# Page scores of a decoder step: the rotated part in 64-row halves, results in two PSUM banks

## The edit

- The rotated keys are laid out so that pages 0 to 3 come to lie in rows 0 to 63 of the transposed chunks and pages 4 to 7 in rows 64 to 127, two pages in each half of a chunk. GpSimd's last two operations write in that order.
- The rotated part of the scores moves behind the latent part of all 8 pages, and uses 64 rows for each page in place of 128; pages i and 4 + i follow each other, so four matmuls in a row address the four 64x64 quarters of the array. The number of matmuls stays as it was.
- Scores of pages 0 to 3 go to bank 1, those of pages 4 to 7 to bank 4. One start flag for each bank and half stands at its first page.
- VectorE multiplies the scores in two operations, one for each bank, and signals after the first one too.
- Bank 1 is also the target of the second turned pair, so from the second group on the first page's keys go ahead of that pair, and the pair waits for VectorE's first multiplication. The row turning behind the last group waits for it as well.

```diff
--- before.py
+++ after.py
@@ -575,7 +575,11 @@
                         own(pool.memset(late[:, :, :, R:RW], 1.0))
                     kp = kpr[:, g, :].rearrange("p (j n) -> p j n", j=G)
                     rt = rtmp[:, 0, :].rearrange("p (j n) -> p j n", j=G)
-                    kr = krot[:, q, :].rearrange("p (j n) -> p j n", j=G)
+                    kr = krot[:, q, :].rearrange("p (c a n) -> p a c n", c=2, a=2)
+
+                    def by_twos(ap):
+                        return ap.rearrange("p (a c n) -> p a c n", a=2, c=2)
+
                     tab = slice(g * G, g * G + G)
 
                     pool.wait_ge(bulk_in[g], 32 + (n // NG + 1) * 2 * G * 16)
@@ -586,8 +590,8 @@
                         pool.wait_ge(s.rotT_ps, n - 1)
                     own(pool.tensor_tensor(rt[:, :, 0:HALF], kp[:, :, HALF:ROPE], sinp[:, tab, 0:HALF], ALU.mult))
                     own(pool.tensor_tensor(rt[:, :, HALF:ROPE], kp[:, :, 0:HALF], sinp[:, tab, HALF:ROPE], ALU.mult))
-                    own(pool.tensor_tensor(kr, kp, cosp[:, tab, :], ALU.mult))
-                    own(pool.tensor_tensor(kr, kr, rt, ALU.add))
+                    own(pool.tensor_tensor(kr, by_twos(kpr[:, g, :]), cosp[:, tab, :].rearrange("p (a c e) n -> p a c (e n)", a=2, c=2), ALU.mult))
+                    own(pool.tensor_tensor(kr, kr, by_twos(rtmp[:, 0, :]), ALU.add))
                     pool.tensor_tensor(rtmp[:, 1, :], kpr[:, g, :], kpr[:, g, :], ALU.mult).then_inc(s.kpe_rot, 1)
 
 
@@ -1330,9 +1334,14 @@
                     if n0 >= 2:
 
                         dve.wait_ge(s.ring_free, n0 - 1)
-                    own(tt(sg.rearrange("p (j n) -> p j n", n=DT), ps[:, 4, :].rearrange("p (j n) -> p j n", n=DT),
-                           per_head(pst[:, 7, :], P, G * H, DT), ALU.mult))
-                    tell(dve.tensor_reduce(pm, sg.rearrange("p (j n) -> p n j", n=P), X, ALU.max), s.pm_ready, n0)
+                    for c in range(2):
+                        ins = tt(sg[:, 256 * c:256 * c + 256].rearrange("p (j n) -> p j n", n=DT), ps[:, 1 + 3 * c, 0:256].rearrange("p (j n) -> p j n", n=DT),
+                               per_head(pst[:, 7, 32 * c:32 * c + 32], P, G * H // 2, DT), ALU.mult)
+                        if c == 0:
+                            tell(ins, s.pm_ready, 2 * n0)
+                        else:
+                            own(ins)
+                    tell(dve.tensor_reduce(pm, sg.rearrange("p (j n) -> p n j", n=P), X, ALU.max), s.pm_ready, 2 * n0 + 1)
 
                 def softmax(k, j):
 
@@ -1848,16 +1857,21 @@
                     pe.wait_ge(s.rotT_evac, n0 + 1)
                     if k == 0:
                         pe.wait_ge(s.qt_ready, L + 1)
+                    def out_of(j, half):
+                        o_ = 64 * (j % 4)
+                        return ps[half:half + 64, 1 if j < 4 else 4, o_:o_ + 64]
+
                     for j in range(G):
                         page = pcT(k * (G // 2) + j // 2)
-                        for c in range(3):
+                        for c in range(2):
                             for half in range(0, P, 64):
-                                so = ps[half:half + 64, 4, 64 * j:64 * j + 64]
-                                if c < 2:
-                                    o_ = (j % 2) * R + c * P + half
-                                    ins = mm(so, page[:, o_:o_ + 64], qt[:, c, 64 * b:64 * b + 64], start=c == 0, stop=False)
-                                else:
-                                    ins = mm(so, rotT[:, j // 4, half:half + 64], qrz[:, j % 4, 64 * b:64 * b + 64], start=False, stop=True)
+                                o_ = (j % 2) * R + c * P + half
+                                mm(out_of(j, half), page[:, o_:o_ + 64], qt[:, c, 64 * b:64 * b + 64], start=j % 4 == 0 and c == 0, stop=False)
+                    for i in range(4):
+                        for j in (i, 4 + i):
+                            w, r = slice(64 * (j // 4), 64 * (j // 4) + 64), 2 * (j // 4) + j % 2
+                            for half in range(0, P, 64):
+                                ins = mm(out_of(j, half), rotT[w, (j // 2) % 2, half:half + 64], qrz[w, r, 64 * b:64 * b + 64], start=False, stop=i == 3)
                     ins.then_inc(s.ps_ps, 1)
 
                 def values(k):
@@ -1872,7 +1886,7 @@
                     ins.then_inc(s.ring_free, 1)
 
                 def maxima_T(k):
-                    pe.wait_ge(s.pm_ready, L * DB * NG + k + 1)
+                    pe.wait_ge(s.pm_ready, 2 * (L * DB * NG + k) + 2)
                     tp(ps[:, 7, 256:384], pm, ident[:]).then_inc(s.pmT_ps, 1)
 
                 def maxima_over(k):
@@ -1888,8 +1902,10 @@
                     for j in range(G):
                         sample_step(k, j)
                         if j % 2 == 0 and j + 2 < G:
-                            if j:
+                            if j or k:
                                 keys(k, j)
+                                if j == 0:
+                                    pe.wait_ge(s.pm_ready, 2 * n0 - 1)
                                 turn_pair(k, j // 2 + 1)
                             else:
                                 turn_pair(k, 1)
@@ -1921,6 +1937,8 @@
                     if t:
                         pe.wait_ge(s.mT_evac, n)
                         pe.wait_ge(s.mT_evac_a, n)
+                    else:
+                        pe.wait_ge(s.pm_ready, 2 * (L + 1) * DB * NG - 1)
                     rows_T(m_rows[t % 2], tok(t), s.mT_ps)
 
                 def project_out(t, c, k0, k1):
```

## The program it belongs to

```python
def _mla_keys(c, kpe, pos, w_uk, g_k):
    k_nope = jnp.einsum('bpr,rhd->bphd', c, w_uk)
    kpe_h = jnp.broadcast_to(kpe[:, :, None, :], k_nope.shape[:3] + (ROPE_DIM,)).astype(k_nope.dtype)
    k = _rmsnorm(jnp.concatenate([k_nope, kpe_h], axis=-1), g_k)
    return _rope_tail(k, pos)          # rotates the last ROPE_DIM = 32 of 96

    def page_step(carry, inp):
        phys, j = inp
        c_blk = cache_ckv[layer, phys]           # 128 x 256
        kpe_blk = cache_kpe[layer, phys]         # 128 x 32
        pos = j * page + jnp.arange(page, dtype=jnp.int32)
        k = _mla_keys(c_blk, kpe_blk, pos, w_uk, g_k)
        sc = jnp.einsum('bthd,bphd->bhtp', q, k).astype(jnp.float32) * MLA_SCALE
        return _online_update(carry, sc, c_blk), None
```

## Where the time went without the edit

| what | value |
|---|---|
| time, median of 3 runs | 2985.49 us (2984.62 to 2989.36) |
| the profiled execution: time, span | 2980.95 us, 2979.2 us |
| PE busy over the span | 2917.3 us (98%), 20229 matmul instructions |
| PE weight loads busy | 1778.0 us (60%) |
| DVE, ACT, POOL busy | 53%, 35%, 11% |
| chain that ended last | PE 90%, DVE 6%, ACT 3%, issue 1% |
| mean granted clock of PE | 0.997 of full speed |
| 2300 to 2500 us (paged stage): PE, DVE, ACT busy | 199.77, 108.94, 84.56 us of 200 |

### One profiled run, no edit

The page is one execution under the profiler, slowest core; times in us unless marked ns, Lnnn a source line. Parts: engine busy times, 40 slices in busy tenths (PEclk is TensorE's granted clock), DMA queues, the critical chain, the costliest instruction groups (busy, mean ns, idle before and its releaser), DMA issues.

```text
span 2979.2 us, 55907 instructions
## 1 busy us (share of the span) xinstructions
PE 2917.3 (98%) x20229; PEld 1778.0 (60%) x20229; DVE 1584.9 (53%) x3545; ACT 1038.0 (35%) x2161; POOL 331.3 (11%) x467
## 2 busy tenths in 40 slices
PE   7999999999999999999999999999999999999999
PEld 4666667755555555555466667666555555555554
DVE  3566656555655555554146566565556555555531
ACT  1333333333444444442023333343243444444410
POOL 1110000001111111110010000000211111111100
PEclk9999999999999999999999999999999999999999
DMA  7000000014122222223520000000422222122322
GB/s 274 30 17 17 17 17 17 14 50 114 50 58 58 57 57 53 63 77 114 196 95 17 17 17 20 15 17 14 131 51 54 57 56 60 51 61 55 104 87 81
DMA packets 192165, 179.56 MB, mean 60 GB/s; under 512 B 93769, under 2 KB 171666, under 8 KB 189842
## 3 DMA queue, kind: packets, MB, share of 16 engines
q1 hardware_dynamic: 190144, 175.18, 19.2%
q10 hardware_dynamic: 1746, 0.81, 0.1%
HBM read 153.41 MB, written 22.50 MB: 59 GB/s over the span
## 4 chain that ended last, share of the span: by engine, by line
PE 90%; DVE 6%; ACT 3%; issue 1%; DMA 0%; POOL 0%; SPq 0%; DVEq 0%; ACTq 0%
PE ps L1842 30%; PE ps L1431 12%; PE ps L1935 7%; PE ps L1858 4%; PE ps L1829 4%; PE ps L1871 4%; PE ps L1664 4%; PE ps L1425 3%; PE ps L1686 2%; PE ps L1629 2%; PE ps L1442 2%; PE ps L1860 2%; PE ps L1437 2%; PE ps L1608 1%; PE ps L1636 1%
## 5 line engine op out<-in xcount | busy, mean ns | idle before, releaser
L1316 DVE TENSOR_REDUCE w_in<-w_in 128x8 f32<-128x512 f32 x512 | 351.3, 686 | 545.4 <-ACT w_in L817 542.1
L1842 PE MATMUL ps<-w_uk,region 128*128 128x512 f32 x1248 | 585.9, 597 | 0.8
L1431 PE MATMUL ps<-w_in,xT 128*128 128x256 f32 (+6 forms) x1360 | 380.2, 433 | 0.5 <-DVE xT L936 0.2
L817 ACT ACTIVATE w_in<-ps 128x512 f32<-128x512 f32 x512 | 305.7, 597 | 210.2 <-PE ps L1842 193.6
L1842 PE MATMUL ps<-w_uk,xT 128*128 128x512 f32 x800 | 376.5, 598 | 0.5
L1842 PEld LDWEIGHTS ps<-w_uk,region 128*128 128x128 f32 x1248 | 216.0, 191 | 190.4 <-issue 189.6
L1431 PEld LDWEIGHTS ps<-w_in,xT 128*128 128x128 f32 (+1 forms) x1360 | 247.6, 186 | 112.1 <-issue 69.3
L538 POOL TENSOR_TENSOR rs<-us,mhalf 128x1 f32<-128x1 f32 (+4 forms) x132 | 130.9, 991 | 1379.5 <-DVE us L974 740.2
L1842 PEld LDWEIGHTS ps<-w_uk,xT 128*128 128x128 f32 x800 | 138.8, 191 | 123.5 <-issue 123.5
L1829 PEld LDWEIGHTS ps<-ident,region 128*128 128x128 f32 x960 | 115.8, 141 | 110.5 <-issue 106.3
L796 ACT COPY region<-ps 128x512 f32<-128x512 f32 x156 | 91.3, 585 | 250.6 <-PE ps L1829 249.4
(11 more groups left out here) (401 smaller groups left out, 4072.0 us busy)
## 6 DMA issues: line engine op xcount, KB each, us to landing
region<-in_cache_ckv SPq DMA_DIRECT2D x480, 128.0 KB, 2.0
w_in<-in_w_in SPq DMA_DIRECT2D x16, 1240.0 KB, 11.1
mix_rows<-xn SPq DMA_DIRECT2D x16, 512.0 KB, 2.9
region<-in_cache_kpe SPq DMA_DIRECT2D x512, 16.0 KB, 1.8
region<-in_w_out SPq DMA_DIRECT2D x8, 1024.0 KB
xt<-in_x_prompt SPq DMA_DIRECT2D x11, 512.0 KB, 4.2
xt<-x_mid SPq DMA_DIRECT2D x11, 512.0 KB, 4.6
region<-in_w_mem_kv SPq DMA_DIRECT2D x2, 2048.0 KB, 24.3
```

Source lines behind the costliest of these rows:

```text
L817: tell(act.activation(sqb[:, j % 2, :], ps[:, 2 + j % 2, :], ACT.Square), s.pkn_sq, np_)
L1316: tell(dve.tensor_reduce(pst[:, 0, j * H:j * H + H], heads(sqb[:, j % 2, :], H), X, ALU.add), s.pkn_red, np_)
L1431: ins = mm(out, xT[:, k, 0:T], w_in[:, k, c0:c0 + w], start=k == 0, stop=k == KD - 1)
L1842: ins = mm(ps[:, 2 + j % 2, :], page[:, o_:o_ + P], w_uk[:, c, :], start=c == 0, stop=c == 1)
```

## Expected

TensorE was taken to bound the stage (busy 199.77 of 200 us). Row halves save 27 us over 64 groups, passages take back 3 us, the new wait nothing: 24 us saved, 2961 us, range 2950 to 2986.

## Timing with the edit

New time over old: 0.9983, so close to no change.

The changed kernel takes 2979.06 us (median, 2977.31 to 2980.93) where the one before takes 2984.54 us (2980.58 to 2989.36): a ratio of 0.9983, 95% interval 0.9976 to 0.9989. That is 5.5 us or 0.17% less, within the 0.2% that the prediction calls no change. It had forecast 24 us less.

What follows compares the result with a forecast made beforehand.

Steps and rivals of the forecast that it cites:

- the 0.2% that the prediction calls no change: Whole kernel: time within 0.2% of the one before, chance 0.13; faster by over 0.2% had 0.79, slower 0.08.
- TensorE bounds the stage, so only its time counts: Whole stage: matmuls are busy 199.77 of 200 us, so nearly all time taken from TensorE counts.
- Two row halves run at once, so the rotated part is 1.8 times faster: Rotated part of scores: falls from 0.95 to 0.53 us a group, saving 0.42 us, 27 us over 64 groups.
- The passage from full rows to halves and back costs 0.05 us a group: Around the rotated part: estimated loss of 0.05 us a group, 3 us in all, taken off the saving.
- the prediction's own opposite case: Scores: quarters gain nothing, each row-mode change drains 0.15 us, twice a group; 19 us more, 3004 us; slower 0.08.
- The factor of 1.8: Other matmuls with 128-column weights: 64 rows take 64 ns each, 128 rows 116 ns; applied to the rotated part.
- The changed order of keys and turned pair is free: Behind the values: the order of keys and turned pair itself removes no wait, as there is none; no cost entered.
- The new wait and the split multiplication cost nothing: Second turned pair: over 1 us to spare at the wait; split adds some 0.15 us to VectorE, which has slack.
- The sum: Whole kernel: 27 us saved by row halves less 3 us for passages, 24 us saved.
- the strongest fear: Scores, in the opposite case: issue of matmul and weight load already at its limit at 29.7 ns, quarters gain nothing.

## Review

### Why the prediction was wrong: the passages between tile shapes

The main cause: taking the rotated part of the scores in four 64x64 quarters of the array in place of two 128x64 halves does double its pace, but going into and out of the 64-row shape costs 0.31 us in each of 64 groups (each group works off 8 pages), and that eats two thirds of the 0.47 us that the pace gives. The prediction had set it down at 0.05 us and so forecast 24 us less, where 5.5 us less were measured (2979.06 against 2984.54 us). Splitting the rotated part into two blocks, with the same matmuls, made `scores_of` 0.31 us longer and the kernel 22 us slower (3000.82 against 2979.06 us). Putting it ahead of the latent part, where a change of shape stands anyway, took 0.15 us from a group and 11 us from the kernel (2968.30 us). With full rows put back and all else as changed, the kernel took 2986.96 us.

- *TensorE bounds the stage, so only its time counts.* Right. The group's start-to-start time fell by 0.114 us, and every part of that is on TensorE; scores, values and keys add up to it (0.16 us in 18 of the groups).
- *Two row halves run at once, so the rotated part is 1.8 times faster.* Right in kind, and the size was a little low. 16 more instructions in a 64-row block cost 0.23 us, 14.4 ns each, where 128-row ones take 29 ns each. 32 instructions so stream in 0.46 us, not 0.53, and the streaming gain is 0.47 us a group (30 us in all), not 0.42.
- *The passage from full rows to halves and back costs 0.05 us a group.* This is the step that failed. Against the kernel with the rotated part put back to full rows and all else as changed, the 64 latent instructions took 2.02 us, not 1.91; the values behind took 1.89 us, not 1.84; and the block itself carries 0.15 to 0.16 us beyond its pace. That makes 0.31 us a group, 20 us in all, where 3 us had been taken off. The weight loads go with it: within a shape each group of loads starts before the one in front has ended, at a change there is a gap of 0.06 to 0.07 us between them. The Trainium skill has the rule under "TensorEngine Tiling (Array Packing)", Tiling Modes, Key Properties: "Changing tiling mode (not just tile) drains the TensorE". This case's trace agrees as far as it can show it, by the gaps in the loads and by the price: 0.31 us for one way in and out (2.95 against 2.64 us of scores).
- *Why it was set so low.* The 0.05 us was an estimate with no row behind it, and the prediction's own opposite case had a better one: 0.15 us for each change, twice a group, 19 us. That price came out, though no row stood behind it either; the other half of that case, that the quarters gain nothing, did not. The factor of 1.8 was read from the busy time of other 64-row matmuls, 4.1 us for 64 instructions in two blocks of 32. A block's busy time leaves out what stands in front of it and behind it, and beside 2 us 0.31 us would not have been much; beside the 0.46 us that 32 quarter instructions stream it is two thirds. Two places in the trace before had a price of passages and were passed over. A turned pair behind the narrower tiles takes 0.49 us up to the next keys, one between keys 0.44 us. And the keys in front of the scores take 1.81 us to the scores' start at 2513.63, those between 128x128 instructions 1.72 us:

```profile
2511.82 1.88 PE L1842 MATMUL ps<-w_uk,region 128*128 128x512 f32 x4
```

- *The changed order of keys and turned pair is free.* Wrong, by some 2 us. In the kernel before with only this order the group takes 21.194 us against 21.144. The instruction that comes first behind the narrower tiles of the values pays for that passage, the keys 0.10 us and the pair 0.05 us; in the 18 groups where other 128x128 transposes come first, the order is free. That kernel took 2987.94 us against 2984.17 us (ratio 1.0015, interval 1.0005 to 1.0024), part of which goes with a lower clock: among executions at a mean clock of 0.995 it is 1.4 us.
- *The new wait and the split multiplication cost nothing.* Right of the new wait: VectorE is done 1.4 to 3.3 us before the pair that waits. Wrong of the split multiplication, by a little: it takes 0.88 us where the one took 0.69, and at the end of each layer TensorE now stands 0.33 us for the maxima, a wait that was there before and had cost nothing, 0.7 us in all. With full rows put back it is 0.18 us, so half of it comes from the split and half from the shorter scores.
- *The sum.* 0.47 us of streaming less 0.31 us of passages is 0.16 us a group, 10.2 us over 64 groups; less 2.2 us (order, 44 groups) and 0.7 us (layers' ends) it is 7.3 us, and the two traces give 7.5 us on TensorE's chain. Measured are 5.5 us, and 5.8 to 6.1 us among executions of the same mean clock. The rest is small enough to be the clock, but no run isolates it.

The clock deserves a line, since it nearly hid the effect in the two profiles, whose spans differ by 2.8 us only. In the changed kernel's profile two stretches outside the score groups were granted half the clock (columns: stretch, length, then busy us and instructions of PE, PEld, DVE, ACT and POOL, then granted clock, DMA share, GB/s):

```profile
685.80:692.60 6.80, 6.80 (x27) 3.99 (x25) 1.27 (x3) 0.97 (x2) 2.52 (x4) 0.50 0.78 164
1569.90:1576.70 6.80, 6.23 (x29) 4.94 (x30) 4.31 (x13) 1.78 (x8) 0.00 (x0) 0.50 0.01 2
```

and in the kernel before neither:

```profile
685.80:692.60 6.80, 6.80 (x48) 4.40 (x49) 3.69 (x8) 1.83 (x4) 2.98 (x5) 1.00 0.80 191
1569.90:1576.70 6.80, 5.47 (x42) 3.91 (x40) 5.65 (x16) 2.75 (x11) 0.00 (x0) 1.00 0.01 4
```

0.50 is 1.2 GHz, 1.00 is 2.4 GHz. At the first stretch a block of 32 query matmuls takes 2.77 us to the next keys in the changed kernel and 1.98 us in the one before, and these keys 3.58 us and 1.82 us. Up to the first scores the changed kernel is 2.35 us behind, between the two layers' groups it loses 2.6 us more, and in the groups it gains 7.9 us. TensorE had stood idle in part just before: of 680 to 686 us it was busy 4.38 us, in both kernels alike. Why the clock fell in one and not in the other is left open.

### What to carry to other kernels

Small tiles in more row and column groups pay by the length of the block that stays in one shape: here a 64-row block saves 15 ns an instruction and costs 0.31 us to enter and leave, so by an estimate from these two figures it breaks even near 20 instructions. 32 of them kept a third of the gain, and with two blocks of 16 the group was 0.15 us longer than with full rows. Put such a block where a change of shape stands already (11 us here), and gather all of one shape into one block before anything is split finer. When a part is reckoned from rows of another place, look at how often that place changes shape, and read gains from start-to-start times, as the busy time of overlapping lines (146.9 to 44.5 us here) says nothing about the end.

### What the runs showed of the hardware beyond that

- What a passage costs depends on what stands behind it. Behind 128x64 tiles, key matmuls of 512 columns take 0.10 us more than between instructions of their own shape (1.82 against 1.72 us), transposes of 128 columns 0.05 us (0.49 against 0.44 us). Why it differs was not isolated.
- Four 64x64 quarters, each a float32 matmul with its own weight load, were fed at 14.4 ns an instruction. The issue of instructions, which had been the strongest fear, is not the limit at 29.7 ns, the pace of full rows.
- Half-clock stretches come and go between executions of one kernel: a second trace of the kernel before has one at 61.8 us, 3.4 us long, that the first has not (granted clock from 61 to 66 us: 0.66 and 1.00). The kernel before took 2982.53 us (median of three) at a mean clock of 0.997 and 2985.93 us (median of six) at 0.995, 1.7 us for each 0.001. A change of 0.2% therefore needs many executions, or the start-to-start time of the parts that it touches.
